# Output projection: a fourth PSUM pair for its fourth tile, and another order of the first pairs

## The chip, the cores and the metric

The kernel runs on the 8 cores of one Trainium2 chip, one sequence of the batch on each core, with no exchange between them. The metric is the device time in microseconds (us) of the slowest core; the median of the runs is compared.

## What is computed

One decoder block on 2048 tokens of width 1024, for each of 8 sequences. Matrix work is in bf16 with float32 sums.

```python
xn = rms_norm(h, pre_mix_norm)
p = xn @ w_in                      # 1024 x 2560, split in five
y_a = b_gate * conv3(c_gate * h_a)
z = conv31(glu_val * sigmoid(glu_gate)) + bias
y_b = silu(layer_norm(z))
mix = concat(y_a, y_b) @ w_out     # the output projection, 1024 x 1024
h = h + rms_norm(mix, post_mix_norm)
ff = (silu(xn2 @ w_gate) * (xn2 @ w_up)) @ w_down   # xn2 = rms_norm(h), 1024 x 2816 and back
h = h + rms_norm(ff, post_ffn_norm)
```

16 learned tokens stand before the sequence and are dropped from the output.

## The kernel before

Every engine has a program written out by hand, and they meet through semaphores. An engine runs its program in order, so what stands behind a wait waits too. PE (TensorE) multiplies, ACT (ScalarE) and DVE (VectorE) read its sums from PSUM, POOL (GpSimd) issues the transfers that cast or add, SP (SyncE) the plain ones.

PSUM has 8 banks of 128 x 512 float32. The stages on PE are, in order: the input projection with both convolutions; the output projection (line 651); the first and the second half of the feed-forward block, each as gate and up products (line 452) and then the down product (line 695).

**Ahead of the output projection.** The last stage of the input projection has 16 units of three products. Its first product uses banks 0 and 1 (read by ACT, line 799, counted by `s_cact`), its second banks 2 and 3 (read by DVE, line 1044, counted by `s_ca`), its third banks 4 and 5 (read by DVE, line 1098, counted by `s_ya`). Banks 6 and 7 hold layer norm sums in units 1 to 4 only; ACT reads bank 6 (counted by `s_msq`), DVE bank 7 at line 1056 (counted by `s_var`). DVE also has the two layer norm lines 1067 and 1070 per piece in this stretch, and ACT the matching silu (line 821).

**The output projection.** There are 16 tiles of 128 tokens. Tile `i` is 2 x 8 matmuls of 512 columns into a pair of banks. Tiles take the pairs 0-1, 2-3, 4-5 in turn, so tile 3 needs what tile 0 has held. For each tile ACT takes the sum of squares of both halves (`post_stats`, line 865), DVE adds them (line 1135), ACT takes the root (line 868), DVE the reciprocal (line 1138) and scales both halves into `h` (`post_norm`, line 1141, counted by `s_post`). ACT starts `post_stats(0)` only when all layer norm silus are done (`s_yb` 32). POOL then adds the tile of `x` to `h[i]` by an accumulating transfer of 512 KB (line 359, counted by `d_h[i]`), with a piece of `w_down` after every second tile (line 367).

**The second normalisation, woven in.** From tile 4 on, ACT squares `h[i-4]` once its transfer has landed (`xn2_norm`, line 702), DVE scales it into `xn` (line 909), PE transposes it through bank 6 or 7 after tiles 6 to 13 (`xn2_tr`, line 459), and DVE copies the transpose into `xn2T` (`xn2_copy`, line 1152, counted by `s_x2T`). Transpose `i` waits for copy `i-2`.

**The feed-forward block.** Weight chunks come in a ring of 6; the first 6 are loaded ahead. The loads of the seventh and eighth (gate and up of the fourth column block, `f=3`) stand on POOL behind the last `h` transfers. PE waits for both before its fourth block, 96 matmuls after the block's start.

Of the kernel before, what the change touches and what calls it, by code (L numbers as in the profile page):

```python
# [15 lines left out]
NG = S // 512  # L16
# [25 lines left out]
def build_nc():  # L42
# [28 lines left out]
    def sb(stack, name, shape, dt, side=None):  # L71
        return stack.enter_context(nc.sbuf_tensor("sb_" + name, list(shape), dt, side=side))

    def sem(name):
        return root.enter_context(nc.semaphore(name))
# [11 lines left out]
    banks = [root.enter_context(nc.psum_tensor("bank%d" % i, [128, 512], F32)) for i in range(8)]  # L87


    y = sb(mixl, "y", [128, 8, S], BF16)  # L90
# [59 lines left out]
    h = sb(hstack, "h", [128, NT, D], F32, R)  # L150
# [10 lines left out]
    M_SH, M_ST, M_STD, M_RS = 51, 83, 99, 115  # L161
# [4 lines left out]
    def scol(c, np_=128):  # L166
        return stats[0:np_, c:c + 1]
# [28 lines left out]
    s_mean, s_msq, s_lstd = sem("s_mean"), sem("s_msq"), sem("s_lstd")  # L196
# [6 lines left out]
    s_var, s_rstd, s_ca, s_cah, s_ya = sem("s_var"), sem("s_rstd"), sem("s_ca"), sem("s_cah"), sem("s_ya")  # L203
    s_tap1, s_tap0 = sem("s_tap1"), sem("s_tap0")
    s_lsub, s_lmul = sem("s_lsub"), sem("s_lmul")
    s_psum, s_prs, s_post, s_res = sem("s_psum"), sem("s_prs"), sem("s_post"), sem("s_res")
# [25 lines left out]
    def bank_d(g):  # L232
        return (2, 4, 0)[g % 8 % 3] if g < 8 else (0, 4, 2)[g % 8 % 3]

    def adds(m):
        return 3 * (m // 4) + m % 4
# [210 lines left out]
    def pe_prog(pe):  # L449
# [6 lines left out]
        def transpose_tile(bank, src, np_, done):  # L456
            tp = bank[:, :].bitcast(BF16).rearrange("p (k t) -> p k t", k=KD)
            for k in range(KD):
                mm = pe.transpose(tp[:, k, 0:np_], src[0:np_, k * 128:(k + 1) * 128], ident_b[0:np_, 0:np_])  # L459
            mm.then_inc(done, 1)  # L460
# [166 lines left out]
        def xn2_tr(i):  # L627
            pe.wait_ge(s_fn, i + 1)
            if i >= 2:
                pe.wait_ge(s_x2T, i - 1)  # L630
            else:
                pe.wait_ge(s_var, NG)
            transpose_tile(banks[6 + i % 2], xn[i % 2], 128, s_tr2)

        pe.wait_ge(d_wo, 64)
        for i in range(NT):
            if i % 4 == 0:
                pe.wait_ge(s_ya, 12 + i // 4 + 1)
                for lc in range(4):
                    pe.wait_ge(d_y[(i + lc) % NYB], 32 * (i // 4 + 1))  # L640
            if i >= 3:
                pe.wait_ge(s_post, 2 * (i - 3) + 2)
            elif i == 0:
                pe.wait_ge(s_cact, 20)
            elif i == 1:
                pe.wait_ge(s_ca, 20)
            else:
                pe.wait_ge(s_ya, 16)
            for dh in range(2):
                for k in range(KD):  # L650
                    mm = pe.matmul(banks[2 * (i % 3) + dh][:, :], y[:, k, i * 128:(i + 1) * 128],  # L651
                                   w_out[:, k, dh * 512:(dh + 1) * 512], start=(k == 0), stop=(k == KD - 1))
                mm.then_inc(s_mix, 1)
            if 6 <= i <= 13:
                xn2_tr(i - 6)
# [3 lines left out]
        for hf in range(2):  # L659
# [22 lines left out]
            for j in range(8):  # L682
# [7 lines left out]
                for dh in range(2):  # L690
                    for f in range(NF):
                        if j == 0 and dh == 0 and f == NF - 1:
                            pe.wait_ge(s_silu, 2 * NF * (hf + 1))
                            pe.wait_ge(s_act, 2 * NF * (hf + 1))
                        mm = pe.matmul(banks[bank_d(g) + dh][:, :], actb[:, f, j * 128:(j + 1) * 128],  # L695
                                       w_down[:, f, dh * 512:(dh + 1) * 512], start=(f == 0), stop=(f == NF - 1))
# [3 lines left out]
    def act_prog(act):  # L700
# [158 lines left out]
        def post_stats(p, bank0, dst, SH, ST, STD):  # L859
            i = p % NT  # L860
            for dh in range(2):
                act.wait_ge(s_mix if p < NT else s_down, 2 * i + dh + 1)
                if p > NT:
                    act.wait_ge(s_psq, 2 * p - 1 + dh)
                act.activation(out=dst[:, dh * 512:(dh + 1) * 512], in_=banks[bank0 + dh][:, :], func=AF.Square,  # L865
                               accum_out=scol(SH + 2 * i + dh)).then_inc(s_psq, 1)
            act.wait_ge(s_psum, p + 1)
            act.activation(out=scol(STD + i), in_=scol(ST + i), func=AF.Sqrt, scale=1.0 / D,
                           bias=EPS_RMS).then_inc(s_pstd, 1)

        def xn2_norm(i):
            act.wait_ge(d_h[i], 16)
            if i >= 10:
                act.wait_ge(d_tr[i % 2], 16 * (i // 2 - 4))
            elif i >= 2:
                act.wait_ge(s_tr2, i - 1)
            norm_stats(i, h[:, i, :], xn[i % 2][:, :], 128, F_SS + i, F_STD + i, s_fsq, s_fstd)
# [4 lines left out]
        act.wait_ge(s_lmul, 16)  # L882
        act.wait_ge(s_yb, 32)
        for i in range(NT):
            post_stats(i, 2 * (i % 3), h[:, i, :], M_SH, M_ST, M_STD)
            if 4 <= i < 12:
                xn2_norm(i - 4)
        for hf in range(2):
# [15 lines left out]
    def dve_prog(dve):  # L904
# [227 lines left out]
        def post_norm(p, bank0, dst, SH, ST, STD, RS):  # L1132
            i = p % NT
            dve.wait_ge(s_psq, 2 * p + 2)
            dve.tensor_tensor(out=scol(ST + i), in0=scol(SH + 2 * i), in1=scol(SH + 2 * i + 1),
                              op=ALU.add).then_inc(s_psum, 1)
            dve.wait_ge(s_pstd, p + 1)
            dve.reciprocal(scol(RS + i), scol(STD + i)).then_inc(s_prs, 1)
            dve.wait_ge(s_prs, p + 1)
            for dh in range(2):  # L1140
                dve.scalar_tensor_tensor(out=dst[:, dh * 512:(dh + 1) * 512], in0=banks[bank0 + dh][:, :],  # L1141
                                         scalar=scol(RS + i), in1=gain_b[:, dh * 512:(dh + 1) * 512], op0=ALU.mult,
                                         op1=ALU.mult).then_inc(s_post, 1)

        def xn2_norm(i):
            norm_apply(i, h[:, i, :], xn[i % 2][:, :], 128, F_STD + i, F_RS + i, gain_a[:, :], s_fstd, s_frs, s_fn)

        def xn2_copy(i):
            j = i % 8
            dve.wait_ge(s_tr2, i + 1)  # L1150
            tp = banks[6 + i % 2][:, :].bitcast(BF16).rearrange("p (k t) -> p k t", k=KD)
            dve.tensor_copy(xn2T[:, :, j * 128:(j + 1) * 128], tp[:, :, :]).then_inc(s_x2T, 1)
# [1 line left out]
        dve.wait_ge(d_gb, 16)  # L1154
        dve.wait_ge(d_ga, 32)
        for i in range(NT):
            post_norm(i, 2 * (i % 3), h[:, i, :], M_SH, M_ST, M_STD, M_RS)
            if 4 <= i < 12:
                xn2_norm(i - 4)
            if 6 <= i <= 13:  # L1160
                xn2_copy(i - 6)
        for hf in range(2):
# [13 lines left out]
            for j in range(8):  # L1176
                i = hf * 8 + j
# [7 lines left out]
    with nc.Block() as block:  # L1185
        block.tensor(pe_prog)
        block.scalar(act_prog)
        block.vector(dve_prog)
        block.gpsimd(pool_prog)
        block.sync(sp_prog)  # L1190
# [50 lines left out]
```

## Time and profile before

| | |
|---|---|
| median of 3 runs | 719.76 us (718.7 to 721.66) |
| the profiled execution's own time | 723.01 us |
| its span on the slowest core (core 4) | 721.5 us |
| spans of the 8 cores | 713.5 to 721.5 us |
| mean granted TensorE clock by core | 0.992 to 0.999 of full speed |
| PE busy, core 4 | 699.4 us, 97% of the span |

The span goes from the first to the last instruction of a core; the time has the launch around it, 1.5 us here. Busy time is the union of an engine's instructions. Where not said otherwise, times are microseconds from the start of the span of core 4.

### The profile page before, as it was taken

The page shows a single profiled execution, that of the slowest core. Times are in us where ns is not written, and L with a number is a line of the kernel's source. Part 1 is how long each engine was busy: PE and PEld are TensorE (multiplying, and loading weights), DVE is VectorE, ACT ScalarE, POOL GpSimd, SP SyncE. Part 2 cuts the span into 40 slices and gives each one's busy share as a digit, 9 for nine tenths or more (in the row PEclk, how much of TensorE's full clock was granted, in tenths as well). Part 3 has the DMA queues.
Part 4 walks back from the last instruction along what each step waited for, and adds up shares of the span by engine and source line. Part 5 has one row for each costly group of instructions (what it writes and reads, how often), then busy time and mean ns, then how long its engine had stood idle before and what let it go on. Part 6 is the DMA issues. An engine that isn't in the chain of part 4 may idle for free.

```text
span 721.5 us, 11488 instructions; the slowest of 8 cores (713.5 to 721.5 us)
## 1 busy us (share of the span) xinstructions
PE 699.4 (97%) x3889; PEld 329.8 (46%) x3889; DVE 289.1 (40%) x492; ACT 233.7 (32%) x520; POOL 132.1 (18%) x257
## 2 busy tenths in 40 slices
PE   6798999999999999999999999999999999999996
PEld 3354545544444544444444444444444444444442
DVE  3456733788867841112211244433211121113332
ACT  5435545565566631111111332212111111112111
POOL 3254751110023232122211100001111111000000
PEclk8899999999999999999999999999999999999999
DMA  7999773545339999777754543314454454301111
GB/s 161 202 227 221 169 161 98 104 86 105 69 70 195 187 180 174 117 112 114 122 80 74 84 93 88 88 59 86 71 78 76 71 86 75 45 0 59 59 59 58
DMA packets 51469, 76.86 MB, mean 107 GB/s; under 512 B 14147, under 2 KB 26563, under 8 KB 51412
## 3 DMA queue, kind: packets, MB, share of 16 engines
q0 software_dynamic: 23648, 48.97, 41.1%
q1 hardware_dynamic: 27764, 27.16, 14.3%
q8 instruction: 32, 0.52, 0.3%
q14 instruction: 25, 0.20, 0.1%
HBM read 90.92 MB, written 8.39 MB: 138 GB/s over the span
## 4 chain that ended last, share of the span: by engine, by line
PE 89%; DMA 5%; DVE 2%; issue 1%; SPq 1%; ACT 1%; DVEq 0%; ACTq 0%; POOLq 0%
PE bank L452 59%; PE bank L695 21%; PE bank L651 6%; DMA sb_y<-x 3%; DMA sb_w_out<-w_in 2%; PE bank L529 2%; PE bank L459 1%; SPq L402 0%; DVE sb_sq L1067 0%; DVE sb_h L1141 0%; DVE sb_gt L969 0%; SPq L380 0%; DVE sb_zb L930 0%; ACT sb_tmpA L746 0%; DVE sb_sq L1070 0%
## 5 line engine op out<-in xcount | busy, mean ns | idle before, releaser
L452 PE MATMUL bank<-sb_xn2T,sb_wr 128*128 128x512 bf16 x1408 | 304.4, 379 | 0.0
L452 PEld LDWEIGHTS bank<-sb_xn2T,sb_wr 128*128 128x128 bf16 x1408 | 137.6, 98 | 166.4 <-issue 0.5
L1170 DVE TENSOR_TENSOR sb_actb<-bank,sb_sring 128x512 bf16<-128x512 f32 x88 | 60.9, 692 | 238.3 <-PE bank L452 236.9
L695 PE MATMUL bank<-sb_w_down,sb_actb 128*128 128x512 bf16 x704 | 152.3, 379 | 0.0
L894 ACT ACTIVATE sb_sring<-bank 128x512 f32<-128x512 f32 x88 | 52.6, 598 | 243.3 <-PE bank L452 243.2
L695 PEld LDWEIGHTS bank<-sb_w_down,sb_actb 128*128 128x128 bf16 x704 | 68.9, 98 | 83.0
L452 PE MATMUL bank<-sb_xnT,sb_wr 128*128 128x512 bf16 (+1 forms) x448 | 85.9, 349 | 0.0
L256 POOL DMA_DIRECT2D sb_wr<-w_gate x44 | 23.3, 530 | 274.6 <-PE bank L452 269.8
L452 PE MATMUL bank<-sb_xnT,sb_w_out 128*128 128x512 bf16 x256 | 60.3, 387 | 1.2 <-DVE sb_xnT L940 1.2
L452 PEld LDWEIGHTS bank<-sb_xnT,sb_wr 128*128 128x128 bf16 x448 | 38.6, 97 | 44.7 <-issue 0.8
L651 PE MATMUL bank<-sb_w_out,sb_y 128*128 128x512 bf16 x256 | 56.9, 379 | 1.7 <-DVE sb_h L1141 1.7
L865 ACT ACTIVATE sb_sq_junk<-bank 128x512 bf16<-128x512 f32 x32 | 19.1, 597 | 106.9 <-PE bank L695 106.9
L311 POOL DMA_DIRECT2D sb_g4mem<-sb_gt x64 | 33.7, 533 | 28.1 <-DVE sb_gt L969 27.0
L651 PEld LDWEIGHTS bank<-sb_w_out,sb_y 128*128 128x128 bf16 x256 | 24.6, 98 | 30.2 <-issue 2.2
L452 PEld LDWEIGHTS bank<-sb_xnT,sb_w_out 128*128 128x128 bf16 x256 | 23.9, 99 | 29.8 <-issue 5.0
L256 POOL DMA_DIRECT2D sb_wr<-w_up x44 | 23.3, 530 | 64.5 <-PE bank L452 64.0
L1113 DVE TENSOR_TENSOR sb_t_tok<-bank,sb_gain_b 128x512 f32<-128x512 f32 x32 | 22.0, 688 | 27.7 <-ACT sb_sq_junk L865 27.3
L1120 DVE TENSOR_TENSOR sb_stats<-sb_stats 128x1 f32<-128x1 f32 x16 | 2.5, 159 | 61.1 <-ACT sb_sq_junk L865 61.1
L1129 DVE SCALAR_TENSOR_TENSOR sb_h<-sb_t_tok,sb_stats,sb_h 128x512 f32<-128x512 f32 x32 | 22.6, 749 | 2.8 <-DVE sb_stats L1124 2.8
L1141 DVE SCALAR_TENSOR_TENSOR sb_h<-bank,sb_stats,sb_gain_b 128x512 f32<-128x512 f32 x32 | 22.6, 747 | 1.7
L723 ACT ACTIVATE sb_zb<-sb_y 128x1024 bf16<-128x1024 f32 x16 | 16.9, 1056 | 19.2 <-DMA sb_y<-x 19.0
L359 POOL DMA_DIRECT2D sb_h<-x x16 | 13.6, 849 | 46.3 <-DVE sb_h L1141 46.3
(103 smaller groups left out, 465.5 us busy)
## 6 DMA issues: line engine op xcount, KB each, us to landing
sb_wr<-w_gate POOLq DMA_DIRECT2D x44, 256.0 KB, 3.5
sb_wr<-w_up POOLq DMA_DIRECT2D x44, 256.0 KB, 4.9
sb_y<-x SPq DMA_DIRECT2D x16, 512.0 KB, 11.8
sb_h<-x POOLq DMA_DIRECT2D x16, 512.0 KB, 9.1
out<-sb_h SPq DMA_DIRECT2D x15, 512.0 KB, 2.6
sb_w_down<-w_down POOLq DMA_DIRECT2D x22, 256.0 KB, 7.2
sb_g4mem<-sb_gt SPq DMA_DIRECT2D x64, 67.0 KB, 3.9
sb_g4mem<-sb_gt POOLq DMA_DIRECT2D x64, 67.0 KB, 3.4
```

Of the source, the lines that this page charges most:

```text
L256: pool.dma_start(out=wring[n % NWR][:, :, :].rearrange("p k e -> p (k e)"), in_=chunks[n][0]).then_inc(d_w[n % NWR], 16)
L311: pool.dma_start(out=g4_rows(m % NRG, 1, sh), in_=gt[m % NRG][:, 1, sh:sh + GSW]).then_inc(d_g4b[m % NRG], 16)
L452: mm = pe.matmul(bank[:, 0:ncol], w[:, k, :], src[:, k, col0:col0 + ncol], start=(k == 0), stop=(k == KD - 1))
L651: mm = pe.matmul(banks[2 * (i % 3) + dh][:, :], y[:, k, i * 128:(i + 1) * 128], w_out[:, k, dh * 512:(dh + 1) * 512], start=(k == 0), stop ...
L695: mm = pe.matmul(banks[bank_d(g) + dh][:, :], actb[:, f, j * 128:(j + 1) * 128], w_down[:, f, dh * 512:(dh + 1) * 512], start=(f == 0), st ...
L723: act.activation(out=junk_x, in_=ystage[:, i % NXS, :], func=AF.Square, accum_out=scol(X_SS + i)).then_inc(s_xsq, 1)
L865: act.activation(out=dst[:, dh * 512:(dh + 1) * 512], in_=banks[bank0 + dh][:, :], func=AF.Square, accum_out=scol(SH + 2 * i + dh)).then_i ...
L894: act.activation(out=sring[n % 2][:, :], in_=bank_a(n)[:, :], func=AF.Silu).then_inc(s_silu, 1)
L1113: dve.tensor_tensor(out=t1_tok[:, cols], in0=banks[bank0 + dh][:, :], in1=gain_b[:, cols], op=ALU.mult).then_inc(s_post, 1)
L1129: dve.scalar_tensor_tensor(out=h[:, i, cols], in0=t1_tok[:, cols], scalar=scol(G_RS + i), in1=h[:, i, cols], op0=ALU.mult, op1=ALU.add).th ...
L1141: dve.scalar_tensor_tensor(out=dst[:, dh * 512:(dh + 1) * 512], in0=banks[bank0 + dh][:, :], scalar=scol(RS + i), in1=gain_b[:, dh * 512:( ...
L1170: dve.tensor_tensor(out=actb[:, f, t2 * 512:(t2 + 1) * 512], in0=bank_u(n)[:, :], in1=sring[n % 2][:, :], op=ALU.mult).then_inc(s_act, 1)
```

## The change

Tiles 0, 1, 2 and 3 of the output projection take the pairs 2-3, 4-5, 0-1 and 6-7. From tile 4 on the pairs are as before. The waits follow: tile 0 waits for `s_ca`, tile 1 for `s_ya`, tile 2 for `s_cact`, tile 3 for the last readers of the layer norm sums in banks 6 and 7. Tiles 4 to 6 wait for the post norm of the tile four before, those from 7 on for that of the tile three before, as earlier. The first two transposes, which use banks 6 and 7, wait for tile 3's post norm. ACT and DVE read the tiles where they now lie. No instruction is added or taken out but waits.

```diff
+    def bank_o(i):
+        return (2, 4, 0, 6)[i] if i < 4 else 2 * (i % 3)
...
             if i >= 2:
                 pe.wait_ge(s_x2T, i - 1)
             else:
-                pe.wait_ge(s_var, NG)
+                pe.wait_ge(s_post, 8)
             transpose_tile(banks[6 + i % 2], xn[i % 2], 128, s_tr2)
...
-            if i >= 3:
+            if i >= 7:
                 pe.wait_ge(s_post, 2 * (i - 3) + 2)
+            elif i >= 4:
+                pe.wait_ge(s_post, 2 * (i - 4) + 2)
             elif i == 0:
+                pe.wait_ge(s_ca, 20)
+            elif i == 1:
+                pe.wait_ge(s_ya, 16)
+            elif i == 2:
                 pe.wait_ge(s_cact, 20)
-            elif i == 1:
-                pe.wait_ge(s_ca, 20)
-            else:
-                pe.wait_ge(s_ya, 16)
+            else:
+                pe.wait_ge(s_msq, NG)
+                pe.wait_ge(s_var, NG)
             for dh in range(2):
                 for k in range(KD):
-                    mm = pe.matmul(banks[2 * (i % 3) + dh][:, :], y[:, k, i * 128:(i + 1) * 128],
+                    mm = pe.matmul(banks[bank_o(i) + dh][:, :], y[:, k, i * 128:(i + 1) * 128],
...
-            post_stats(i, 2 * (i % 3), h[:, i, :], M_SH, M_ST, M_STD)
+            post_stats(i, bank_o(i), h[:, i, :], M_SH, M_ST, M_STD)
...
-            post_norm(i, 2 * (i % 3), h[:, i, :], M_SH, M_ST, M_STD, M_RS)
+            post_norm(i, bank_o(i), h[:, i, :], M_SH, M_ST, M_STD, M_RS)
```

## Rows read from the trace of the kernel before

**Rows 1.** The page, busy time, share of the span and instructions.

```profile
PE 699.4 (97%) x3889; PEld 329.8 (46%) x3889; DVE 289.1 (40%) x492; ACT 233.7 (32%) x520; POOL 132.1 (18%) x257
```

**Rows 2.** The chain that ended last, core 4: start, duration, work.

```profile
210.51 13.97 PE bank L651 x64
...
259.14 20.72 PE bank L452 x96
279.87 131.39 PE bank L452 x608
```

**Rows 3.** Waits of PE: total, times, longest; core 4, same on every core.

```profile
PE bank L651 <- DVE sb_h L1141: 1.7, 1, 1.7
```

**Rows 4.** Timeline, core 4, releases and starts of tiles 0 to 3.

```profile
144.73 0.42 DVE L1056 TENSOR_TENSOR sb_mv<-bank,sb_mv 128x256 f32<-128x256 f32 x1 [0.29 <-ACT sb_mv L807]
...
195.85 0.68 DVE L1044 TENSOR_TENSOR sb_xn<-bank,sb_tmpA 128x512 bf16<-128x512 f32 x1
...
198.29 10.52 PE L651 MATMUL bank<-sb_w_out,sb_y 128*128 128x512 bf16 x48
...
200.61 0.69 DVE L1098 TENSOR_TENSOR sb_y<-bank,sb_tmpB 128x512 bf16<-128x512 f32 x1 [0.17 <-DVE sb_tmpB L1081]
...
205.48 0.60 ACT L865 ACTIVATE sb_h<-bank 128x512 f32<-128x512 f32 x1
...
208.96 1.41 DVE L1141 SCALAR_TENSOR_TENSOR sb_h<-bank,sb_stats,sb_gain_b 128x512 f32<-128x512 f32 x2
...
210.51 4.69 PE L651 MATMUL bank<-sb_w_out,sb_y 128*128 128x512 bf16 x21 [1.70 <-DVE sb_h L1141]
```

**Rows 5.** Windows: busy by engine, granted clock, DMA share, GB/s.

```profile
209.00:213.00 4.00, 2.49 (x12) 1.20 (x13) 3.10 (x8) 2.43 (x11) 0.90 (x1) 1.00 0.00 0
...
267.00:280.00 13.00, 12.99 (x61) 5.76 (x60) 2.11 (x4) 2.39 (x4) 2.83 (x6) 1.00 1.00 156
```

**Rows 6.** Timeline, core 4, the second normalisation between the tiles.

```profile
217.68 0.60 ACT L865 ACTIVATE sb_h<-bank 128x512 f32<-128x512 f32 x1 [1.04 <-PE bank L651]
...
218.83 1.04 ACT L702 ACTIVATE sb_xn<-sb_h 128x1024 bf16<-128x1024 f32 x1
...
219.29 1.41 DVE L1141 SCALAR_TENSOR_TENSOR sb_h<-bank,sb_stats,sb_gain_b 128x512 f32<-128x512 f32 x2
...
220.88 1.28 DVE L909 SCALAR_TENSOR_TENSOR sb_xn<-sb_h,sb_stats,sb_gain_a 128x1024 bf16<-128x1024 f32 x1
...
246.09 0.68 DVE L1152 COPY sb_xn2T<-bank 128x1024 bf16<-128x1024 bf16 x1
...
247.72 0.61 PE L459 MATMUL bank<-sb_ident_b,sb_xn 128*128 128x128 bf16 x8
...
250.29 0.68 DVE L1152 COPY sb_xn2T<-bank 128x1024 bf16<-128x1024 bf16 x1
...
251.62 0.61 PE L459 MATMUL bank<-sb_ident_b,sb_xn 128*128 128x128 bf16 x8
```

**Rows 7.** Three transfers of core 4: issue duration (ns) and start, then landing.

```profile
L359 POOL DMA_DIRECT2D sb_h<-x x1: 898/898/898, 210.9 to 210.9; - x1
DMA to landing us min/median/max: 7.4/7.4/7.4
...
L359 POOL DMA_DIRECT2D sb_h<-x x1: 845/845/845, 249.5 to 249.5; - x1
DMA to landing us min/median/max: 7.0/7.0/7.0
...
L256 POOL DMA_DIRECT2D sb_wr<-w_up x1: 530/530/530, 266.7 to 266.7; - x1
DMA to landing us min/median/max: 13.0/13.0/13.0
```

**Rows 8.** Core 3: landing of its first accumulating transfer after the issue.

```profile
DMA to landing us min/median/max: 5.8/5.8/5.8
```

**Rows 9.** Timeline, core 6, PE at the fourth column block.

```profile
276.89 3.40 PE L452 MATMUL bank<-sb_xn2T,sb_wr 128*128 128x512 bf16 x15 [1.23 <-DMA sb_wr<-w_up]
```

## Prediction, made before the changed kernel was run

> **What bounds the kernel now.** I read the page first, then the chain that ended last, then PE's waits core by core, and then the timeline around the first tiles of the output projection.
>
> The page shows PE busy for 699.4 us of 721.5 [rows 1]. The reader should see that only PE's idle time, some 22 us, is open to a change that takes no matmul away. The chain of work is PE's own from the output projection to the end but for one detour: PE starts the stretch of 64 matmuls at 210.51 [rows 2] after waiting 1.70 us for DVE's scaling of tile 0 into `h` [rows 3, 4]. Tiles 0, 1 and 2 run from 198.29 to 208.81 without a gap; tile 3 needs tile 0's banks, and those are free only at 210.37 (208.96 + 1.41) [rows 4]. Tile 0 is late because ACT starts on it at 205.48, after the last silu of the layer norm, though its sums had been there since 201.75. The same 1.7 us wait stands in the trace of every one of the 8 cores [rows 3], so whichever core ends last has it.
>
> Where the feed-forward block starts decides the rest: on core 4 it starts at 259.14 and PE then runs to the end with nothing on the chain but itself [rows 2]. So the question is how much earlier the block starts, and whether its weights are there.
>
> **The change, part by part.** One tile is 16 matmuls: 10.52 us for 48 gives 3.45 to 3.5 us a tile, and I take 3.45, the distance of the tiles' starts [rows 4].
>
> Tile 0 now waits for the last reader of banks 2-3, done at 196.53 (195.85 + 0.68) [rows 4]; PE comes at 198.29. Cost nothing, with 1.8 us of cover.
>
> Tile 1 now waits for the last reader of banks 4-5, which ends at 201.30 (200.61 + 0.69) [rows 4]. From the end of a DVE instruction to PE's start took 0.14 us at tile 3 (210.37 to 210.51), so it is free at 201.44 and PE comes at 201.75: cost nothing, but the cover is only 0.3 us. Before, tile 2 had this wait with 3.8 us of cover. The cover moves with PE, since this DVE work hangs on PE's last products. From 0 to 0.2 us; I take 0.
>
> Tile 2 takes the pair 0-1, last read by ACT before tile 0 began, so nothing. Tile 3's banks 6-7 were last read at 144.73 to 145.15 [rows 4], 63 us earlier. It starts at 208.81 in place of 210.51: **minus 1.70 us**. Its extra wait instructions are on semaphores long reached.
>
> Tile 4 now comes at 212.26 and needs tile 0's post norm, done at 210.37: 1.7 us of cover. Tiles 5 and 6 come at 215.7 and 219.2 and need the post norms of tiles 1 and 2, the first transpose comes at 222.6 and needs that of tile 3. That is 5.3, 8.8 and 12.2 us after tile 0's, and one is 1.41 us of work on DVE [rows 4]. All free.
>
> Now what is late next. PE is 1.70 us ahead, and the other engines must keep up with it. Up to tile 4's second half ACT waits for PE (1.04 us at 217.68 [rows 6]), so ACT moves too. But then it needs the transfer of `x` onto `h[0]`. Its issue hangs on tile 0's post norm, which does not move: issued at 210.93, landed 7.4 us later, at 218.33 [rows 7]. Before, ACT came to it at 218.83 [rows 6]; now it would come at 217.13 and wait till about 218.4. ACT thus gains 0.45 us there instead of 1.70. DVE's scaling at 220.88 stood behind tile 4's post norm, which ended at 220.70 (219.29 + 1.41) [rows 6], a quarter of a microsecond after ACT's root was there; without that DVE gains 0.45 + 0.25 = 0.70. From tile 7 on ACT and DVE are bound by each other: both copies shown are 4.20 us apart while PE's transposes are 3.90 apart [rows 6], so this pair keeps its own time, 0.70 earlier, and PE runs into it at the end:
> - Transpose 6 was at 247.72 and would be at 246.02. It needs copy 4, which ended at 246.77 (246.09 + 0.68) [rows 6]; now 246.07, plus 0.14 of signal, 246.21. PE waits 0.19.
> - Transpose 7 was at 251.62 and would be at 251.62 - 1.70 + 0.19 = 250.11. It needs copy 5, ended at 250.97; now 250.27 + 0.14 = 250.41. PE waits 0.30.
>
> Given back: **0.49 us**. Bounds: 0, when the transfer lands by 217.1; and 1.19, when ACT and DVE do not move at all (transpose 6 waits 246.91 - 246.02 = 0.89, and transpose 7 250.97 + 0.14 - 250.81 = 0.30). I take 0.5, as core 4's own 7.4 us asks. The eight cores have 5.8 us (core 3 [rows 8]) to 7.4 (core 4) for it, and where it is short little or nothing is given back.
>
> The Trainium skill (DMA: Bandwidth & Descriptors, Anatomy of one DMA) says that a transfer of GpSimd costs about 2.0 us fixed and its bytes at 436 GB/s. For 512 KB that is an estimated 3.2 us, landing well ahead of ACT, and by it the sum would be the full 1.70 (the second rival below). The trace differs for an accumulating transfer, with no bytes moved at all in 209 to 213 [rows 5] and 7.4 us to the landing [rows 7], so the sum goes by the row.
>
> So the feed-forward block starts 1.2 us earlier, at 257.9. Its fourth column block needs gate and up chunks behind the last `h` transfers. Up was issued at 266.65 and landed 13.0 us later, at 279.65, and PE took it at 279.87 [rows 2, 7]: 0.2 us of cover on core 4, and on core 6 none, PE waits 1.23 us there [rows 9]. Does the landing move? Its issue hangs on PE's products and moves 1.2. The queue is drained around 250 (a transfer issued at 249.5 lands in 7.0 us, less than the first one with nothing ahead of it [rows 7]), so the transfers ahead of it also move with their issues, those of the last tiles by 0.7 to 1.2. I take 1.1 for the landing and so **0.1 us** given back. Bounds: 0, and all of the 1.2 less the 0.2 of cover, if the landing stays where it was (156 GB/s and a share of 1.00 in 267 to 280 [rows 5] could be a queue at its limit).
>
> The granted clock is 1.00 in the window that holds the gap and in the later one shown [rows 5], full speed, 2.4 GHz, so closing it gives only its own length.
>
> **Sum.** -1.70 + 0.49 + 0.1 = **-1.1 us**. Of the profiled execution 723.01 becomes 721.9. That execution lies 3.25 above the median of the runs, and what is taken here is the same for all cores, so I move the median by as much. The median 719.76 becomes **718.7 us**, 0.15% less. Between two medians of this kernel 0.5% (3.6 us) is about what can be told from no change, its own runs being 3 us apart.
>
> **The rivals.**
> 1. *Full return.* The transfer onto `h[0]` lands early enough on the core that ends last, and no transpose waits: -1.7, 718.1 us. For it: 5.8 us on core 3 [rows 8], and the Trainium skill's rule named above. Against: 7.4 on core 4, the slowest.
> 2. *Given back at the fourth column block.* The landing of the up chunk is set by the queue, not by its issue. PE comes early and waits until 279.65 as before; only the 0.2 us of cover is gained: 719.5 us. For it: the transfer share of 1.00 up to 280 [rows 5], core 6 already waiting [rows 9]. Against: the 7.0 us transfer of 249.5 [rows 7].
> 3. *Slower.* Tile 1's wait for `s_ya` 16 has 0.3 us of cover. The taps of the last unit on DVE stand ahead of it, behind two layer norm pieces. Were that line to end more than 1.1 + 0.3 = 1.4 us later relative to PE, the change would lose; to lose over 0.5% it would have to be 5 us late, which would also delay the silus that ACT waits for. At a lateness of 2.5 us the time is 720.8. Nothing moves ahead of it, and its distance from tile 0's start, 2.3 us, is the same on the other cores.
> 4. *The change does nothing.* Tile 3 would have to wait for something else: 719.8 us. The waits it has are 63 us old, so this needs a gap that the trace does not name.
>
> **How the numbers follow.** Chances: -1.1 with part given back 0.50; full return 0.27; given back at the fourth block 0.15; slower by tile 1's wait 0.04; nothing 0.04. The likeliest gives 718.7. Cases alone span 718.1 to 720.8, but the three runs of before lie up to 1.9 us from their median; the range is 716.3 to 721.2. Every case is within 0.5% by itself; the tails of the measurement give 0.05 for faster by more, and together with rival 3 0.03 for slower by more. Same 0.92.
>
> **What would show it.** PE's wait on line 1141 gone in every core. Tile 3 starting 10.5 us after tile 0, not 12.2. ACT's line 702 waiting for the transfer for the first time, by about 1 us on a core like 4. Waits of PE before the last two transposes of 0.2 and 0.3 us. The start of the feed-forward block 1.2 to 1.7 us nearer to tile 0 than 60.85 us. The wait for the up chunk on one or two cores as large as on core 6 before, or larger if rival 2 holds. The prediction is wrong if PE waits at tile 1, if the transpose waits sum to over 1 us, or if a new wait for a chunk takes the gain.

## The result and the profile after

The changed kernel took 719.13 us in the median of 21 runs beside 720.37 us for the kernel before in 21 runs on the same chips: 0.9979 of before, with a 95% interval of 0.9969 to 0.9989. That is 1.2 to 1.5 us less, within the 0.5% that the prediction called no change, but clear of zero. One run of each kernel, in which a die was disturbed, is left out of the ratio.

The time of the slowest core scatters by 3 to 4 us between runs, and the cores reach the output projection at different times (190.6 to 198.3 us in the profile before). The profile tells more if each core is read from its own clock mark. I call **the stage** the time from the first matmul of tile 0 to the first of the feed-forward block. Both starts stand in PE's timeline. The second one before, on core 4:

```profile
258.98 16.35 PE L452 MATMUL bank<-sb_xn2T,sb_wr 128*128 128x512 bf16 x75
```

The chain in [rows 2] puts this block at 259.14, where the matmul ahead of it had ended; its first matmul starts at 258.98. Before, the stage was 258.98 - 198.29 = 60.69 us on core 4, and 60.68 or 60.69 on all eight cores. After, it is 59.79, 58.83, 58.92, 59.55, 60.30, 59.34, 59.56 and 59.39 us on cores 0 to 7, 59.46 in the mean: **1.23 us less**. Everything behind the stage is as it was: 462.2 to 462.5 us to the span's end on every core of both profiles but core 6 before, with 463.7, which waited 1.23 us for its weights [rows 9].

The timeline of PE on core 1 after, where the most was gained (start, duration, engine, line, operation, count):

```profile
191.12 24.34 PE L659 MATMUL bank<-sb_w_out,sb_y 128*128 128x512 bf16 x112
215.30 0.61 PE L462 MATMUL bank<-sb_ident_b,sb_xn 128*128 128x128 bf16 x8
...
249.95 6.42 PE L455 MATMUL bank<-sb_xn2T,sb_wr 128*128 128x512 bf16 x29
```

Seven tiles, 112 matmuls, now run without the gap of [rows 3, 4]. The stage is 58.83 us, so closing the gap was worth 60.69 - 58.83 = **1.86 us** and not 1.70. The reader sees why in [rows 4]: tiles 0 to 2 start to end are 10.52, but the next tile can start 3 x 3.455 = 10.36 after the first, since a matmul begins before the one ahead has drained. Idle time of 1.70 counts from the drained end; the start of tile 3 moved by 1.86.

The same view on core 4, the slowest in this execution:

```profile
195.51 24.34 PE L659 MATMUL bank<-sb_w_out,sb_y 128*128 128x512 bf16 x112
...
227.49 0.61 PE L462 MATMUL bank<-sb_ident_b,sb_xn 128*128 128x128 bf16 x8
...
231.66 0.61 PE L462 MATMUL bank<-sb_ident_b,sb_xn 128*128 128x128 bf16 x8
...
235.86 0.61 PE L462 MATMUL bank<-sb_ident_b,sb_xn 128*128 128x128 bf16 x8
...
248.46 0.61 PE L462 MATMUL bank<-sb_ident_b,sb_xn 128*128 128x128 bf16 x8
...
255.81 6.42 PE L455 MATMUL bank<-sb_xn2T,sb_wr 128*128 128x512 bf16 x29
```

The first tiles are as on core 1. But from the third to the fourth transpose it takes 4.17 us and then 4.20, no longer 3.90, five times in all: PE has taken on the pace of ACT and DVE and loses 1.47 us of the 1.86. PE's list of waits names none of these pieces of 0.3 us; the distances of starts show them. ACT's waits on core 4 show where it starts:

```profile
214.78 1.06 ACT L710 ACTIVATE sb_xn<-sb_h 128x1024 bf16<-128x1024 f32 x1 [0.41 <-DMA sb_h<-x]
...
219.11 1.06 ACT L710 ACTIVATE sb_xn<-sb_h 128x1024 bf16<-128x1024 f32 x1 [0.87 <-DMA sb_h<-x]
...
223.62 1.06 ACT L710 ACTIVATE sb_xn<-sb_h 128x1024 bf16<-128x1024 f32 x1 [1.04 <-DMA sb_h<-x]
...
227.62 1.06 ACT L710 ACTIVATE sb_xn<-sb_h 128x1024 bf16<-128x1024 f32 x1
231.82 1.06 ACT L710 ACTIVATE sb_xn<-sb_h 128x1024 bf16<-128x1024 f32 x1
...
244.42 1.06 ACT L710 ACTIVATE sb_xn<-sb_h 128x1024 bf16<-128x1024 f32 x1
```

ACT waits for the transfers of `x` onto `h[0]`, `h[1]` and `h[2]`, 2.3 us in sum. None of these waits was there before; [rows 6] show the first square without one. By core the sums are 1.8, 0, 0.8, 1.4, 2.3, 1.2, 1.6 and 1.2 us, and what each core lost of the 1.86 goes with them (0.96, 0, 0.09, 0.72, 1.47, 0.51, 0.73, 0.56).

The eighth and last square shows how much of this lateness reaches PE. Counted from the start of tile 0 it comes at 48.91 us on core 4 (244.42 - 195.51), and at 46.99 to 47.01 us in experiment 3 below, where no landing holds ACT. On each of the seven cores that lost time, the loss is the start of this square less 47.44 us, to 0.01 us. So the first 0.4 us of lateness costs nothing, and what comes on top is lost in full.

The third transfer of core 4, issue and landing, after and then before:

```profile
L362 POOL DMA_DIRECT2D sb_h<-x x1: 842/842/842, 212.4 to 212.4; - x1
DMA to landing us min/median/max: 11.1/11.1/11.1
...
L359 POOL DMA_DIRECT2D sb_h<-x x1: 844/844/844, 215.2 to 215.2; - x1
DMA to landing us min/median/max: 9.4/9.4/9.4
```

The first landed in 6.5 us here, 0.9 less than in [rows 7], the third in 11.1 in place of 9.4. That the change made it later is not shown, as these landings scatter by core: the third is issued 16.9 us after tile 0 with and without the change, and it landed in 9.0 to 10.9 us on the eight cores before and in 9.0 to 11.1 after. What the change moves is ACT, which comes to its first square 18.8 us after tile 0 on core 1, where nothing holds it, and came 20.5 us after it before.

### The profile page after: what moved, and what is told of

It is laid out like the page before. It is cut to its first block, busy times and chain, and to the rows that moved or that the text cites. A ratio compares the mean times of both kernels' runs of the same rounds, so it can differ in the third digit from the quotient of the medians.

```text
span 718.1 us, 11489 instructions; the slowest of 8 cores (712.2 to 718.1 us)
## 1 busy us (share of the span) xinstructions
PE 699.8 (97%) x3889; PEld 329.9 (46%) x3889; DVE 288.7 (40%) x492; ACT 233.0 (32%) x520; POOL 132.5 (18%) x257
## 4 chain that ended last, share of the span: by engine, by line
PE 83%; DMA 7%; issue 3%; DVE 3%; ACT 2%; SPq 1%; DVEq 0%; ACTq 0%; POOLq 0%
PE bank L455 58%; PE bank L703 21%; DMA sb_y<-x 5%; PE bank L659 2%; DMA sb_h<-x 2%; PE bank L532 2%; SPq L405 1%; ACT sb_xn L710 1%; ACT sb_h L873 1%; PE bank L462 1%; DVE sb_h L1149 0%; DVE sb_xn2T L1160 0%; SPq L383 0%; DVE sb_xn L938 0%; DVE sb_sq L1075 0%
## 5 line engine op out<-in xcount | busy, mean ns | idle before, releaser
L455 PE MATMUL bank<-sb_xnT,sb_w_out 128*128 128x512 bf16 x256 | 58.6, 379 | 1.2 <-DVE sb_xnT L948 1.2
L731 ACT ACTIVATE sb_zb<-sb_y 128x1024 bf16<-128x1024 f32 x16 | 16.9, 1053 | 15.1 <-DMA sb_y<-x 14.9
```

The source lines that it names most:

```text
L455: mm = pe.matmul(bank[:, 0:ncol], w[:, k, :], src[:, k, col0:col0 + ncol], start=(k == 0), stop=(k == KD - 1))
L731: act.activation(out=junk_x, in_=ystage[:, i % NXS, :], func=AF.Square, accum_out=scol(X_SS + i)).then_inc(s_xsq, 1)
```

## The experiments

The stage by core is the measure in all of them; the ratios stand beside it. Line numbers shift by a few between the kernels.

**1. Tile 3 waits again.** Pairs and order as after, but tile 3 waits for tile 0's post norm.

```diff
             else:
-                pe.wait_ge(s_msq, NG)
-                pe.wait_ge(s_var, NG)
+                pe.wait_ge(s_post, 2)
```

> Stage means: from the first matmul of tile 0 to the first of the feed-forward block; 60.69 us on every core before, 58.83 to 60.30 by core after (mean 59.46). Here the changed kernel keeps its pairs and its order, but tile 3 waits for tile 0's post norm although its own banks are free. My theory (the wait of tile 3, 1.86 us of stage with its refill, is the whole of the change) expects the wait back on every core at 1.7 us, the stage at 60.7 and the time equal to before within 0.1%. The rival that the new order of the pairs or the later waits of tiles 4 to 6 carry part of the gain expects a stage of 60.0 to 60.3.

Measured: stage 60.67 or 60.68 us on all eight cores, ratio to before 0.9996 (0.9973 to 1.0019). PE's waits on its slowest core, for the output projection:

```profile
PE bank L658 <- DVE sb_h L1148: 1.7, 1, 1.7
```

The wait alone is the change. The new order and the relaxed waits of tiles 4 to 6 give nothing by themselves.

**2. Own pair, old order.** Tiles 0 to 3 on pairs 0-1, 2-3, 4-5, 6-7, so tile 4 follows tile 1 on 2-3.

```diff
-        return (2, 4, 0, 6)[i] if i < 4 else 2 * (i % 3)
+        return (0, 2, 4, 6)[i] if i < 4 else 2 * (i % 3)
...
             elif i >= 4:
-                pe.wait_ge(s_post, 2 * (i - 4) + 2)
+                pe.wait_ge(s_post, 2 * (i - 3) + 2)
```

The waits of tiles 0 to 2 are those of the kernel before.

> Tile 3 has banks 6-7, but tiles 0, 1, 2 keep the old order 0-1, 2-3, 4-5, so tile 4 (pair 2-3) needs tile 1's post norm instead of tile 0's. My theory: no wait at tile 3; tile 4 waits about 0.5 us (on core 4 after, tile 1's post norm ends at 209.73 and tile 4 would start at 209.33, plus 0.14 of signal), the stage is 0.1 to 0.5 us longer than after, mean 59.6 to 59.9. Rival, the order is of no matter since ACT and DVE set the stage's end anyway: mean 59.46 as after. Rival, the order is what counts: 60.7.

Measured: stage 59.36 to 59.38 us on six cores, 59.63 and 60.30 on the other two, 59.52 in the mean; ratio 0.9992 (0.9976 to 1.0008). On core 3:

```profile
PE bank L659 <- DVE sb_h L1149: 0.4, 1, 0.4
```

All eight cores have this wait at tile 4, 0.54 us by the distance of the starts (the first transpose comes 24.72 us after tile 0, after 24.18), the size that I expected. The mean of the stage is however only 0.06 above after, less than I gave it: PE's lead is smaller by the 0.54, and it would have lost some of it anyway. Six cores had no other wait here. So the order is worth 0.54 us only if the lead can be kept. The ratio does not tell this kernel from the one before or the one after.

**3. Half of the transfer of x.** It tests what takes the gain back. The second half of the residual is left out.

```diff
-            pool.dma_start(out=h[:, i, :], in_=x_rows(x_v, i), accum_op=ALU.add).then_inc(d_h[i], 16)
+            pool.dma_start(out=h[:, i, 0:512], in_=x_rows(x_v, i)[:, 0:512], accum_op=ALU.add).then_inc(d_h[i], 16)
```

> The changed kernel, but the accumulating transfer of x onto h carries only the first 512 of 1024 columns (the second half of the residual is left out). My theory (what is given back comes from late landings of these transfers, which hold ACT and then the transposes): ACT waits for no such transfer, PE waits at no transpose, and the stage is 58.83 us on all 8 cores. Rival, the pair of ACT and DVE with its own 4.20 us a tile against PE's 3.90 gives it back whatever the transfers do: the stage stays at 59.46 in the mean and up to 60.3.

Measured: stage 58.82 or 58.83 us on all eight cores. ACT has no wait for a transfer on any core, and its squares still come every 4.20 us on core 5:

```profile
228.63 1.06 ACT L710 ACTIVATE sb_xn<-sb_h 128x1024 bf16<-128x1024 f32 x1
...
232.83 1.06 ACT L710 ACTIVATE sb_xn<-sb_h 128x1024 bf16<-128x1024 f32 x1
...
245.43 1.06 ACT L710 ACTIVATE sb_xn<-sb_h 128x1024 bf16<-128x1024 f32 x1
```

The last is the eighth, 46.99 us after this core's tile 0 (198.44).

The slower pace of ACT and DVE alone, without a late start, doesn't reach PE before the eighth transpose. The rival of the pace alone has fallen. One execution, so its 721.06 us say nothing.

**4. The kernel before with half of the transfer.** The same edit in the kernel before, also without the second half of the residual.

> The kernel before with only the first 512 columns of x added onto h (the second half of the residual is left out). If the transfers matter only once tile 3 no longer waits, nothing changes: the wait of 1.7 us at tile 3 stays, the stage is 60.69 us on all cores. If the shorter transfers gain something by themselves, the stage is below 60.6.

Measured: stage 60.68 or 60.69 us on all cores, the wait of 1.7 us in place. The transfers had slack before the change and cost the stage nothing.

**5. Pieces of w_down held back.** They come between tiles 9 and 15 and no longer from tile 1 on, so the queue is shorter where ACT waits.

```diff
-            while f < (i + 1) // 2:
+            while f < (i + 1) // 2 - 4:
```

> The changed kernel, but GpSimd issues the first pieces of w_down after tiles 9, 11, 13, 15 and no longer after 1, 3, 5, 7, so they do not stand between the transfers of x. My theory: transfers from the third on land 1 to 3 us earlier, the first two do not; ACT's waits for them shrink to those for the first two, the stage falls to 58.9 to 59.3 in the mean, and the time by 0.2 to 0.5 us against after (0.9973 of before). Rival, the given-back time is the pair of ACT and DVE or the first two transfers alone: stage 59.46, time as after (0.9979).

Measured: stage 58.83 us on seven cores and 58.87 on one; ratio 0.9984 (0.9967 to 1.0001). ACT's squares on core 4:

```profile
212.77 1.06 ACT L710 ACTIVATE sb_xn<-sb_h 128x1024 bf16<-128x1024 f32 x1 [0.26 <-DMA sb_h<-x]
...
216.45 1.06 ACT L710 ACTIVATE sb_xn<-sb_h 128x1024 bf16<-128x1024 f32 x1 [0.22 <-DMA sb_h<-x]
...
219.86 1.06 ACT L710 ACTIVATE sb_xn<-sb_h 128x1024 bf16<-128x1024 f32 x1
```

Better than I expected of it: also the first two waits shrank, to 0.8 us in sum at most. The second transfer, issued ahead of the first piece, landed in 7.3 us in the mean of the cores after 8.1 in the changed kernel, and the third, which had a piece ahead of it, in 7.7 after 10.1; that a piece slows also what was issued ahead of it rests on the first of these alone, one execution beside one. The expected gain in time was not seen, and the ratio does not tell this kernel from the changed one. In the profiled execution PE waited 1.2 us on core 3 and 0.5 on core 5 for the up chunk of the fourth column block, as core 6 did before [rows 9].

**6. All pieces behind the chunks.** No piece between the tiles, and two behind every second chunk from the twenty-fourth on.

```diff
-            while f < (i + 1) // 2:
-                pool.dma_start(out=w_down[:, f:f + 1, :], in_=w_down_v[:, f:f + 1, :]).then_inc(d_wd, 16)
-                f += 1
...
-            if n % 2 == 1 and f < NF:
+            for _ in range(0 if n % 2 == 0 or n < 23 else min(2, NF - f)):
```

> The changed kernel with no piece of w_down between the transfers of x at all; two pieces go behind every second weight chunk from the twenty-fourth chunk load on until all 22 are issued. My theory: the queue is shorter in the output projection and ahead of the fourth column block. The stage is 58.8 us on all cores, ACT's waits for the transfers of x are those of the first two at most (0.8 us in sum on a core), and no core waits for the up chunk (1.2 and 0.5 us on two cores when the pieces were held back to tiles 9 to 15, 1.2 us on one core before). The time is 0.9965 to 0.9980 of before. Rival, the accumulating transfers alone fill the queue: a wait for the up chunk of 0.2 to 1.2 us stays on one or two cores.

Measured: stage 58.82 or 58.83 us on seven cores and 59.15 on core 0, where ACT still waited 1.0 us in sum, more than the 0.8 that I expected at most; no core waited for a chunk. Ratio 0.9980 (0.9967 to 0.9994), that of the changed kernel.

**7. The copy under the root.** DVE copies a transpose between its sum and its reciprocal of a later tile, where it had waited for ACT's root.

```diff
                               op=ALU.add).then_inc(s_psum, 1)
+            if between is not None:
+                xn2_copy(between)
             dve.wait_ge(s_pstd, p + 1)
...
-            if 6 <= i <= 13:
-                xn2_copy(i - 6)
```

Here `between` is `i - 7` for tiles 7 to 14.

> The changed kernel with DVE's copy of a transpose moved between its sum and its reciprocal of a later tile, where it waited 0.40 us for ACT's root. This takes the period of the pair ACT and DVE from 4.20 to about 3.8 us, below PE's 3.90. If this pair's own pace turns a late landing into waits of PE, the stage shrinks to 58.8 to 59.1 in the mean although the transfers land as late as after (ACT still waits 0.8 to 2.3 us for them). If the landings alone decide, the stage stays at 59.4 in the mean.

Measured: stage 58.82 or 58.83 us on all eight cores, while ACT waits for the transfers about as long as after (0.4 to 2.0 us in sum, 1.3 in the mean of the cores in both). Ratio 0.9979 (0.9961 to 0.9998). The wait for the root on core 4 of the changed kernel, then DVE and ACT on core 3 of this run:

```profile
231.98 0.17 DVE L1146 RECIPROCAL sb_stats<-sb_stats 128x1 f32<-128x1 f32 x1 [0.40 <-ACT sb_stats L876]
```

```profile
227.65 0.15 DVE L1143 TENSOR_TENSOR sb_stats<-sb_stats 128x1 f32<-128x1 f32 x1
227.72 0.68 DVE L1162 COPY sb_xn2T<-bank 128x1024 bf16<-128x1024 bf16 x1
...
228.04 1.06 ACT L710 ACTIVATE sb_xn<-sb_h 128x1024 bf16<-128x1024 f32 x1
228.32 0.15 DVE L1148 RECIPROCAL sb_stats<-sb_stats 128x1 f32<-128x1 f32 x1
...
231.75 1.06 ACT L710 ACTIVATE sb_xn<-sb_h 128x1024 bf16<-128x1024 f32 x1
```

The squares are 3.71 us apart, under PE's 3.90, and a late start is caught up. So two things must meet to take the gain back: a late landing, and a pair of engines too slow to make it good. Curing either is enough for the stage; the time of the slowest core is too coarse to show it, with ratios of 0.9980 and 0.9979 beside the 0.9979 of the changed kernel.

**8. Both cures.** The edits of 6 and 7 together.

> The changed kernel with both cures: no piece of w_down between the transfers of x, and DVE's copy between its sum and its reciprocal. Each alone brought the stage to 58.8 us, which is the matmuls and transposes without any idle time, so together they can't bring more there: stage 58.83 us on all 8 cores and no wait of PE between tile 0 and the feed-forward block. The wait for the up chunk, not seen with the pieces gone, stays away. Time 0.9970 to 0.9982 of before. If the two cures add up beyond the stage, the ratio is below 0.9965.

Measured: stage 58.82 or 58.83 us on all eight cores, no wait of PE in it, none for a chunk. 719.78 us in the median of 12 runs beside 722.32 before: ratio 0.9962 (0.9946 to 0.9977), lower than I had expected and just below the 0.9965 that I had named for cures that add up beyond the stage. But its interval overlaps that of the changed kernel and the stage has nothing left to give, so that it is faster than each cure alone is not shown.

**9. Tile 0 on pair 4-5.** It takes the cover from the wait that rival 3 named: tile 0 waits for `s_ya` 16, tile 1 for `s_ca`, tile 4 for tile 1's post norm.

```diff
-        return (2, 4, 0, 6)[i] if i < 4 else 2 * (i % 3)
+        return (4, 2, 0, 6)[i] if i < 4 else 2 * (i % 3)
```

> The changed kernel with tiles 0 and 1 swapped in their pairs: tile 0 has banks 4-5 and waits for the last third product's reader. Its cover is then minus 3.1 us in place of plus 0.3: DVE's line ends 2.32 + 0.69 = 3.01 us after the point where tile 0 starts, plus 0.14. Expected: PE waits 3.0 to 3.2 us before tile 0, on every core, and nothing at the later tiles; the stage counted from tile 0 is 58.8, since ACT and DVE then have 3.1 us more of a lead; from the last projection matmul it is 2.4 us longer than after. A rival reading of the cover, that the line hangs on something other than PE, expects the wait to vary by core by more than 0.3.

Measured: PE waits 2.99 or 3.00 us on all cores, so the line keeps its distance from PE and the cover at tile 1 is real. Six cores have a stage of 58.82 or 58.83. Cores 3 and 5 have 60.51 and 60.48, which I had not expected: PE's clock fell after the wait. PE's start, the windows of core 3 (busy by engine, then granted clock, DMA share, GB/s), and one window of core 0, which kept its clock:

```profile
196.63 0.59 PE L661 MATMUL bank<-sb_w_out,sb_y 128*128 128x512 bf16 x2 [2.99 <-DVE sb_y L1108]
```

```profile
196.00:198.00 2.00, 1.37 (x5) 0.57 (x6) 1.90 (x4) 0.00 (x0) 0.00 (x0) 0.84 0.83 163
198.00:200.00 2.00, 2.00 (x6) 0.76 (x5) 1.17 (x2) 1.67 (x4) 0.00 (x0) 0.50 0.04 10
200.00:202.00 2.00, 2.00 (x9) 0.81 (x8) 0.00 (x0) 1.20 (x4) 0.00 (x0) 0.81 0.33 94
```

```profile
196.00:198.00 2.00, 1.26 (x6) 0.61 (x7) 1.90 (x4) 0.00 (x0) 0.00 (x0) 1.00 0.86 159
```

## Why the prediction was right, and where its sizes were off

The median forecast, 718.7 us, and the measured 719.13 differ by 0.4; as a change, -1.1 us was forecast and -1.2 to -1.5 measured, -1.23 by the stage in the mean of the cores. The mechanism held. That the number came so near is in part luck, as the core it was worked out for shows.

- *The forecast for core 4.* The sum of 1.1 us was added up from core 4's rows, and core 4's stage became only 60.69 - 60.30 = 0.39 us shorter. Its transposes waited 1.47 us in sum, beyond the 1 us that the prediction had named as a sign of being wrong. The mean of the eight cores is near the forecast because the others lost less.
- *Tiles 0, 1 and 2 cost nothing.* Right. No core has a wait before tile 3, and experiment 9 confirms that the reader of banks 4-5 keeps its distance from PE.
- *Tile 3: minus 1.70 us.* The mechanism was right, as experiment 1 shows; the term was mis-sized. It is 1.86, since the start of the next tile and not the drained end is what moves.
- *The transfer onto `h[0]` comes late and PE runs into the pair of ACT and DVE.* Right as a chain: late landing, ACT, DVE's copy, transposes. The size, 0.49 on a core like 4, was off: 0 to 1.47 us by core, 0.63 in the mean. I carried over the landings of the kernel before and let only the first one be late. On core 4 the first came earlier (6.5 us) and the second and third later, 8.7 and 11.1 in place of 7.8 and 9.4, and it is for the third that ACT waited longest. The first wait alone, 0.41 us, would have cost next to nothing, as the first 0.4 us of lateness is free. That the bound was 1.19 was wrong too: it took ACT and DVE as standing still, and they moved back.
- *0.1 us at the fourth column block.* Not seen: no core of the profiled execution after waits for the chunk. But the wait is there in other executions, with or without the change: 1.2 us on a core before, 0.2 on one in experiments 1 and 2, 0.9 in 9, 1.2 and 0.5 in 5. It differs by core and by execution, as the margin of 0.2 us let one expect, and no run shows it to be a price of the change.
- *The sum.* Two errors cancelled, which is luck: 0.16 too little for the wait, 0.14 too little for what is given back in the mean (and 0.1 too much at the chunk).
- *The full return, and the price behind it.* The Trainium skill (DMA: Bandwidth & Descriptors, Anatomy of one DMA) gives a price for a transfer from which the prediction estimated 3.2 us for 512 KB. No transfer of `x` onto `h` landed so early: the shortest after is 5.3 us (core 6), and those of core 4 are 6.5 to 13.0 us. The full return, the first rival of the list though the prediction once calls it the second, was there on core 1 alone and on core 2 nearly, with landings of 5.6 us and more on core 1. Where experiment 3 halved these transfers, the full return came on all cores.

## What to carry to other kernels

A wait that is taken off a busy engine gives back what the engines behind it can follow. Before counting it, compare the pace of each of them with that of the bound one, and look for what does not move with it, here transfers whose issue hangs on other work. Where the pace of a helper engine is slower than the bound one's, a late start stays, and what exceeds the helper's lead, 0.4 us here, is lost; moving a short independent instruction into a wait of 0.40 us cured this as well as shortening the queue did.

Measure a small change by a stage on each core, from start to start. Here it was the same to 0.01 us on eight cores where the time of the slowest core moved by 3 to 4.

## What the runs showed of the hardware

After PE had stood idle for 2.99 us before tile 0 (experiment 9), its granted clock fell on 2 of 8 cores to 0.50, the lower level of 1.2 GHz. On core 3 it fell 0.6 to 0.8 us into the next work by the windows shown (0.84 in 196 to 198, with PE starting at 196.63), on core 5 with the start of it, and it was back at full speed some 3 us later. It cost 1.69 and 1.66 us of the stage; the windows of core 3 give 0.32 + 1.00 + 0.38 = 1.70 us for the clock alone. The other six cores, idle as long, kept the full clock, and in none of the other ten profiles does any core's clock fall in this stage. After the idle 1.70 us of the kernel before no core fell, in three profiles with 24 cores: their stages are 60.67 to 60.69 us. The Trainium skill (TensorE: Matmul & The Clock Gate, What's actually happening) lists 1.2 GHz as the level of an idle TensorE, which agrees with these two cores and not with the other six. Why two cores fell and six did not stays open. So rival 3 was priced too low: a wait of 2.99 us at tile 1 could have cost over half as much again, an estimate from the 1.69 us beside the 2.99.
